# Latent projections among the last gate tiles, and state-space batches three and a half half-tiles apart

## What was changed

The 20 projection tiles now stand in the order 14 gates, three latents, gate, rotary key, gate. All engines walk through this one list, and TensorE's tiles alternate between two pairs of banks throughout. Batch `b` begins at half tile `7 * b // 2 + 2` in place of `4 * b + 2`; the last channel rows, the latent statistics and their broadcasts, and the last modulation each have a half tile of their own. The statistics and broadcasts use banks 6 and 4 to 5, and the first queries and keys use banks 4 to 7. Gates 14 and 15 go to two buffers `gst_late` in the place of the `w_ada` buffers.

```diff
@@ -96,7 +96,11 @@
 
     U_U = 0
     U_GATE = 4
-    U_CKV, U_CQ, U_KR = 20, 21, 23
+    U_CKV, U_CQ, U_KR = 18, 19, 22
+
+    TILES = ("gate",) * 14 + ("latent",) * 3 + ("gate", "rotary", "gate")
+    POSITION_OF = [p for p, kind in enumerate(TILES) if kind == "gate"]
+    GATE_OF = {p: n for n, p in enumerate(p for p, kind in enumerate(TILES) if kind == "gate")}
 
     LATENTS = ((2,), (0, 1))
...
         ada_acc = sb("ada_acc", [P, 1024])
+        place(0)
+        gst_late = sb("gst_late", [P, 2, SEQ])
         place(12)
...
+        def batch_start(b):
+
+            return 7 * b // 2
+
+        LAST_ROWS, LAST_MOD = 31, 33
...
+
+                for p in range(len(TILES)):
+                    projection_unit(p)
+                    for b in range(8):
+                        if batch_start(b) // 2 + 3 == p:
+                            ub_load(b)
+                    for q in range(2 * KT):
+                        if 7 * q // 8 + 2 == p:
+                            ada_pair(q)
...
                     if b:
-                        split_lo(pool, l, U_GATE + 2 * b)
+                        split_lo(pool, l, U_GATE + (2, 4, 5, 7, 9, 11, 12)[b - 1])
                     inputs()
-                    if b:
-                        split_lo(pool, l, U_GATE + 2 * b + 1)
+                    if b in (1, 3, 4, 5, 7):
+                        split_lo(pool, l, U_GATE + {1: 3, 3: 6, 4: 8, 5: 10, 7: 13}[b])
                     outputs()
-                for n in (U_CKV, U_CQ, U_CQ + 1):
-                    split_lo(pool, l, n)
-                split_lo(pool, l, U_KR, 0, KR)
+                for u in range(U_GATE + 14, U_HEAD):
+                    split_lo(pool, l, u, 0, KR if u == U_KR else PLAIN)
...
 
                 def s5_part(h):
 
-                    b, part = divmod(h - 2, 4)
-                    if part == 0 and b >= 2 and b % 2 == 0:
-                        gate_modulation(b // 2 - 1)
-                    if 0 <= b < 8:
-                        (batch_transposes, batch_states, batch_shifts, batch_outputs)[part](b)
-                    if part == 2 and b >= 2 and b % 2 == 0 and b < 8:
-                        channel_rows(b // 2 - 1)
+                    for b in range(8):
+                        part = h - batch_start(b) - 2
+                        if part == 0 and b >= 2 and b % 2 == 0:
+                            gate_modulation(b // 2 - 1)
+                        if 0 <= part < 4:
+                            (batch_transposes, batch_states, batch_shifts, batch_outputs)[part](b)
+                        if part == 2 and b >= 2 and b % 2 == 0:
+                            channel_rows(b // 2 - 1)
+                    if h == LAST_ROWS:
+                        channel_rows(3)
+                        wait(pe, toe_ready, l, 8)
+                        latent_squares(0)
+                    elif h == LAST_ROWS + 1:
+                        wait(pe, yt_ev, l, 8)
+                        latent_scale(0)
+                    elif h == LAST_MOD:
+                        gate_modulation(3)
+                    elif h == LAST_MOD + 1:
+                        latent_squares(1)
+                    elif h == LAST_MOD + 2:
+                        wait(pe, lat_rb_ready, l, 1)
+                        latent_scale(1)
...
-                for t in range(2 * KT):
-                    unit_ready(pe, l, U_GATE + t)
-
-                    wait(pe, z_act, l, 2 * t + 2 if t < 2 else 7 + t)
-                    for half in range(2):
-                        half_unit(U_GATE + t, 2 * (t % 2), half)
-                        if t == 1 and half == 0:
-                            wait(pe, z_act, l, 8)
-                        s5_part(2 * t + half)
-
-
-                def latent_unit(u):
-                    unit_ready(pe, l, u)
-                    for half in range(2):
-                        half_unit(u, 2 * (u - U_CKV), half)
-                        if u < U_CQ + 1:
-                            s5_part(32 + 2 * (u - U_CKV) + half)
-
...
-                            last = pe.matmul(ps[:, 2 * side, t:t + 1], lat_sq[:, a, t * P:(t + 1) * P], mean_col[:, :],
+                            last = pe.matmul(ps[:, 6, side * TT + t:side * TT + t + 1], lat_sq[:, a, t * P:(t + 1) * P], mean_col[:, :],
...
-                        last = pe.matmul(ps[:, 2 * side + t // 4, (t % 4) * P:(t % 4 + 1) * P],
+                        last = pe.matmul(ps[:, 4 + t // 4, (t % 4) * P:(t % 4 + 1) * P],
...
-                wait(pe, z_act, l, 7 + 2 * KT)
-                latent_unit(U_CKV)
-                wait(pe, z_act, l, 8 + 2 * KT)
-                latent_unit(U_CQ)
-                channel_rows(3)
-                latent_squares(0)
-                wait(pe, yt_ev, l, 8)
-                latent_unit(U_CQ + 1)
-                latent_scale(0)
-                latent_squares(1)
-                latent_scale(1)
-                wait(pe, toe_ready, l, 8)
-                wait(pe, y_gelu, l, 8)
-                wait(pe, mod_ready, l, 4)
-                latent_unit(U_KR)
+                for p, kind in enumerate(TILES):
+                    unit_ready(pe, l, U_GATE + p)
+
+                    if p < 2:
+                        wait(pe, z_act, l, 2 * p + 2)
+                    elif TILES[p - 2] == "gate":
+                        wait(pe, z_act, l, 9 + GATE_OF[p - 2])
+                    else:
+                        wait(pe, lat_sq_ready, l, U_GATE + p - 2 - U_CKV + 1)
+                    for half in range(2):
+                        half_unit(U_GATE + p, 2 * (p % 2), half)
+                        if p == 1 and half == 0:
+                            wait(pe, z_act, l, 8)
+                        s5_part(2 * p + half)
...
                 wait(pe, lat_ready, l, 3)
+                wait(pe, mod_ready, l, 4)
                 for t in range(2):
-                    queries(QE, 0, t, t)
+                    queries(QE, 0, t, 4 + t)
                 for t in range(2):
-                    keys(0, t, 2 + t)
+                    keys(0, t, 6 + t)
                 wait(pe, kr_done, l, 2)
+                wait(pe, z_act, l, 8 + 2 * KT)
...
+                def gate(t):
+                    wait(act, unit_used, l, U_GATE + POSITION_OF[t] + 1)
+
+                    if t >= 2:
+                        wait(act, gst_spilled[t % 2], l, 16 * (t // 2))
+                    if t == GST_LATE:
+
+                        wait(act, ada_used, l, 4 * KT)
+                    b = 2 * (POSITION_OF[t] % 2)
+                    dst = (gst_late if t >= GST_LATE else gst)[:, t % 2, :]
+                    act.activation(dst, pair(b), ACT.Sigmoid).then_inc(z_act.sem, 1)
+                    wait(act, z_act, l, 9 + t)
+                    act.dma_start(gate_dram[t], dst).then_inc(gst_spilled[t % 2].sem, 16)
+
+                for p in range(len(TILES)):
+                    s5_part(2 * p)
+                    if 2 * p == LAST_ROWS + 1:
+                        latent_scale(0)
+                    if 2 * p == LAST_MOD + 1:
+                        latent_rms(1)
+                    u = U_GATE + p + 2
+                    split_hi(act, l, u, 0, KR if u == U_KR else HEAD if u >= U_HEAD else PLAIN)
+                    if 2 * p == LAST_ROWS + 1:
+                        latent_hi(0)
+                    if TILES[p] == "latent":
+                        latent(U_GATE + p - U_CKV)
+                    if 2 * p == LAST_MOD + 1:
+                        latent_scale(1)
+                    if TILES[p] == "rotary":
+                        latent_hi(1)
+                        latent_hi(2)
+                    if TILES[p] == "gate":
+                        gate(GATE_OF[p])
+                    s5_part(2 * p + 1)
+                    if 2 * p + 1 == LAST_ROWS:
+                        latent_rms(0)
...
-                gate_modulation(3)
-                wait(dve, mod_ready, l, 4)
-                dve.scalar_tensor_tensor(a2[:, :], mod[:, 4, :], 1.0, pcol[:, ROW_N2:ROW_N2 + KT], ALU.add, ALU.mult)\
-                    .then_inc(a2_ready.sem, 1)
-
...
-                for s in range(2):
-                    wait(dve, gst_spilled[s], l, 16 * KT)
-
                 def latent_rms(side):
                     wait(dve, lat_std, l, side + 1)
                     dve.reciprocal(rstd[:, side, :], std[:, side, :]).then_inc(lat_rstd.sem, 1)
@@ -2089,8 +2107,15 @@
 
                 latent_rms(0)
                 latent(0)
+                gate_modulation(3)
+                wait(dve, mod_ready, l, 4)
+                dve.scalar_tensor_tensor(a2[:, :], mod[:, 4, :], 1.0, pcol[:, ROW_N2:ROW_N2 + KT], ALU.add, ALU.mult)\
+                    .then_inc(a2_ready.sem, 1)
+                for side in gst_spilled:
+
+                    wait(dve, side, l, 16 * (GST_LATE // 2))
+                latent_lo(0)
                 latent_rms(1)
-                latent_lo(0)
                 latent(1)
...
```

(42 more changed lines are left out.)

## What the kernel has to compute

```python
for l in range(DEPTH):                                    # DEPTH = 2, SEQ = D_MODEL = 1024
    ...
    h = rms_norm(x, norm1_g[l]) * (1.0 + sc1) + sh1
    z = h @ w_in[l]
    u, cq_in, ckv_in, kr_in, gate_a, gate_b = jnp.split(z, split_pts, axis=-1)   # 512, 256, 128, 32, 1024, 1024
    y_a = s5_mixer(u, ...) @ w_a_out[l]                   # 32 groups, 64 states, 16 channels each
    y_b = mla_mixer(cq_in, ckv_in, kr_in, ...) @ w_b_out[l]   # norms cq_in and ckv_in; q, k, v from them; rotary kr_in
    merged = jax.nn.sigmoid(gate_a) * y_a + jax.nn.sigmoid(gate_b) * y_b
    x = x + g1 * (merged @ w_out[l])
    ...                                                   # SwiGLU feed-forward
```

## Where the time went without the edit

| | |
|---|---|
| median of the runs | 3465.75 us |
| the runs | 3465.4, 3465.75, 3468.68 us |
| profiled execution, its own time | 3466.75 us |
| span of the profile | 3464.9 us |
| PE (matmul) busy | 3226.9 us, 93% |
| DVE (VectorE) busy | 1667.2 us, 48% |
| ACT (ScalarE) busy | 1013.7 us, 29% |
| POOL (GpSimd) busy | 974.6 us, 28% |
| PE in the chain that ended last | 86% |

### Its profile

How to read it: one execution, slowest core, us unless ns; L and a number is a source line. 1 busy time by engine, 2 the same in 40 slices (tenths; PEclk the granted TensorE clock), 3 DMA queues, 4 the chain that set the end, 5 groups by cost and what they waited for, 6 DMA issues and landing times.

```text
span 3464.9 us, 42628 instructions
## 1 busy us (share of the span) xinstructions
PE 3226.9 (93%) x15640; PEld 2704.1 (78%) x15640; DVE 1667.2 (48%) x1859; ACT 1013.7 (29%) x1387; POOL 974.6 (28%) x543
## 2 busy tenths in 40 slices
PE   2799989999889999999989998999988999999997
PEld 1788879987668887888788887898766778877875
DVE  7778628765452222222378772787455132222223
ACT  1323237762121111111132333677212211111112
POOL 2265322222222222221236541132232212212212
PEclk6899989999989999999999998999998999999998
DMA  5355410013531111111135451011353111111111
GB/s 162 142 163 155 129 51 15 23 47 127 164 75 54 48 43 48 48 42 48 43 123 165 136 155 58 11 26 35 121 170 86 43 49 48 42 48 48 43 48 55
DMA packets 280231, 272.13 MB, mean 79 GB/s; under 512 B 68574, under 2 KB 234636, under 8 KB 278796
## 3 DMA queue, kind: packets, MB, share of 16 engines
q1 hardware_dynamic: 273452, 228.21, 22.0%
q10 hardware_dynamic: 6624, 41.95, 3.3%
HBM read 226.00 MB, written 44.11 MB: 78 GB/s over the span
## 4 chain that ended last, share of the span: by engine, by line
PE 86%; DVE 5%; issue 4%; ACT 2%; DMA 1%; POOL 1%; SPq 1%; DVEq 0%; ACTq 0%; POOLq 0%
PE ps L512 22%; PE ps L515 21%; PE ps L514 21%; PE ps L1268 3%; PE ps L1252 2%; PE ps L1257 2%; PE ps L1256 2%; PE ps L1289 2%; PE ps L1288 2%; DVE ada_acc L1790 2%; PE ps L1054 1%; PE ps L1055 1%; PE ps L1056 1%; DMA ada_raw<-in_w_ada 1%; PE ps L1087 1%
## 5 line engine op out<-in xcount | busy, mean ns | idle before, releaser
L497 POOL TENSOR_TENSOR wlo<-raw,whi 128x1024 fp32r<-128x1024 f32 (+3 forms) x290 | 544.6, 1886 | 2057.7 <-ACT whi L489 2056.8
L489 ACT ACTIVATE whi<-raw 128x1024 fp32r<-128x1024 f32 (+3 forms) x290 | 242.7, 859 | 1825.4 <-PE ps L515 1754.6
L512 PE MATMUL ps<-h_hi,whi 128*128 128x512 f32 x2048 | 655.8, 401 | 24.3 <-DVE h_lo L1886 10.1
L514 PE MATMUL ps<-h_lo,whi 128*128 128x512 f32 x2048 | 646.9, 397 | 0.0
L515 PE MATMUL ps<-h_hi,wlo 128*128 128x512 f32 x2048 | 646.6, 397 | 0.0
L512 PEld LDWEIGHTS ps<-h_hi,whi 128*128 128x128 f32 x2048 | 383.5, 190 | 111.5 <-POOL wlo L497 11.1
L514 PEld LDWEIGHTS ps<-h_lo,whi 128*128 128x128 f32 x2048 | 389.0, 190 | 92.8
L515 PEld LDWEIGHTS ps<-h_hi,wlo 128*128 128x128 f32 x2048 | 388.0, 189 | 91.9
L2228 DVE TENSOR_TENSOR silu<-silu,ps 128x1024 f32<-128x1024 f32 x44 | 53.8, 1222 | 830.4 <-PE ps L515 809.3
L2240 DVE SCALAR_TENSOR_TENSOR x_sb<-ps,mod,x_sb 128x1024 f32<-128x1024 f32 x176 | 223.9, 1281 | 216.9 <-PE ps L515 216.9
L512 PE MATMUL ps<-hid_hi,whi 128*128 128x512 f32 x704 | 223.3, 398 | 6.5 <-DVE x_sb L2240 6.5
(11 more groups left out here) (290 smaller groups left out, 4955.9 us busy)
## 6 DMA issues: line engine op xcount, KB each, us to landing
ada_raw<-in_w_ada SPq DMA_DIRECT2D x112, 512.0 KB, 4.2
raw<-in_w_in SPq DMA_DIRECT2D x92, 256.0 KB, 3.7
raw<-in_w_gate SPq DMA_DIRECT2D x88, 256.0 KB, 3.2
raw<-in_w_up SPq DMA_DIRECT2D x88, 256.0 KB, 3.3
raw<-in_w_down SPq DMA_DIRECT2D x88, 256.0 KB, 2.9
gate_scratch<-gst ACTq DMA_DIRECT2D x32, 512.0 KB, 3.4
gl<-gate_scratch SPq DMA_DIRECT2D x32, 512.0 KB, 4.2
xs_scratch<-x_sb ACTq DMA_DIRECT2D x2, 4096.0 KB, 12.4
```

The source lines that it names most:

```text
L489: last = act.activation(dst(whi[:, s, :]), src(raw[:, s, :]), ACT.Copy)
L497: last = pool.tensor_tensor(dst(wlo[:, s, :]), src(raw[:, s, :]), dst(whi[:, s, :].bitcast(F32)), ALU.subtract)
L512: pe.matmul(o, w_h, x_h, start=first, stop=False)
L514: pe.matmul(o, w_h, x_l, start=False, stop=False)
```

## Forecast, written ahead of the run

TensorE was taken to set the pace from gate tiles to first scores. Savings of 4.3 + 3 + 1.5 + 2 = 10.8 us a layer, 21.6 in two, less 1.6 for new waits, gave 3445.75 us, range 3437 to 3459.

## On the chip

Slower: a run takes 1.7% more time than it did.

The kernel after the change takes 3527.12 us (3523.76 to 3528.82, 4 runs), beside 3466.64 us for the kernel before: a ratio of 1.0173, interval 1.0155 to 1.019. It is outside the forecast range of 3437 to 3459 us and on the other side. The profiled execution has a span of 3524.1 us. PE is busy for 3230.7 us, where it was 3226.9 us: no work was added, and TensorE stands longer.

A forecast was written before the change was run, and what follows sets the result against it.

The forecast's parts named there:

- It runs the same 20 tiles and 8 batches: TensorE, gate tiles to first scores: its work is the same in either kernel; only idle and slowed stretches can change.
- The latent tail: Three small TensorE waits at last channel rows and latent statistics hide behind gate tiles: 4.3 us saved a layer.
- The wait before the first scores: TensorE's 9.3 us wait, tied to the rotary key, mostly stays: estimated 7.3 us, 2 us saved a layer.
- The clock lost behind those waits: Slowed TensorE matmul pairs, squares and second broadcast regain clock: 3 us plus 1.5 of 2.5 us a layer.
- Small new waits: Allowance given back from the 21.6 us saving of two layers: 1.6 us.
- The strongest way to the other side: VectorE and GpSimd late in closer batches, TensorE stalling and losing clock: near 3478 us; slower overall given 0.06.
- The other terms: Savings in small waits, clock and wait before first scores: 10.8 us a layer, 21.6 in two.

## Looking back

### Why the prediction was wrong

The main cause of the measured 3527.12 us (before 3466.64) is the order of SyncE's list of loads. The change moved the 16 pairs of `w_ada` loads one to three positions earlier. Pairs 1 and 9 thereby came ahead of the input loads (`ub`) of state-space batches 0 and 4. A pair waits for VectorE to free its buffers, and everything behind it in the list waits too. TensorE stood 67.2 us for batch inputs over 12 waits, 50.3 us of it in the four long ones at batches 0 and 4 of the two layers. With those two pairs alone issued one position later, behind these inputs, the changed kernel took 3471.4 us; with those two pairs alone pulled ahead of them in the old kernel, that kernel went from 3467.04 to 3520.65 us. Step by step:

- **"It runs the same 20 tiles and 8 batches, so only its idle and slowed stretches can change."** Right: PE busy 3230.7 us against 3226.9 us.
- **The latent tail, spread among gate tiles, gives back 4.3 us of small waits a layer.** Right. All three waits (2.8, 0.9, 0.6 us) are gone in both layers, hidden behind a half tile each.
- **The wait before the first scores shrinks from 9.3 to 7.3 us.** Nearly: it is 7.65 us. The key is ready earlier, but ScalarE first evicts the last gate (520.09 to 521.09 us), and GpSimd's subtractions (2.36, 2.34 and 2.48 us) still follow one after another.
- **The clock lost behind those waits comes back, 4.5 us a layer.** Right in the kernel after: in both layers the 32 one-column products of the second squares took 3.63 us, before 4.44 and 4.86 us, and the broadcast behind them 1.95 us in place of 3.78. It is not certain: with the batch inputs one position earlier the same products took 4.71 us in the first layer, and the pairs of matmuls behind them went at 0.85 us for five pairs.
- **"Small new waits", 1.6 us in all.** This term failed. It was 67.2 us of waits on `ub`, and slowed matmuls behind the long ones (after the wait of 16.49 us, some five pairs at 0.85 us in place of 0.47). I had costed the move of the batches on TensorE, VectorE and GpSimd, and had not followed SyncE's list, where the diff changes the places of the pairs against the inputs. The rows to see it were there: in the kernel before, VectorE's second product, which frees a buffer, ends at 199.27 us, and the first `ub` goes out at 180.78 us, ahead of the loads that wait for it. The eight short waits, 17 us of the 67.2, are part of the same failed term, but not of the two pairs: with the two pairs put back, 19.8 us of short waits were left.
- **The strongest way to the other side: VectorE and GpSimd late in closer batches, 3478 us.** Named the wrong mechanism. With all pairs one position later, at the same close spacing, TensorE waited once for VectorE, 3.3 us, in two layers.

The other terms were near the mark in sum. With all pairs one position later the changed kernel took 3449.41 us beside 3466.18 us, 16.8 us less, where their sum was 21.6 us. In its profiled execution, one of its faster ones, the stage from the first gate tile to the first scores was 8.8 us shorter than before in the first layer, which has the 3.3 us wait, and 11.8 us in the second, where 10.8 us each had been forecast. A part of the gain needs the weight tiles as well as the inputs ahead of the pairs: with the inputs alone moved one position earlier the kernel took 3461.37 us. ScalarE then stood up to 13.9 us for weight tiles and evicted late, and TensorE stood 9 us for its evictions; with all pairs later both kinds of wait are gone.

### What to carry to other kernels

When a change moves work on a compute engine, write down the list of the issuing engine too, and for each load name what it waits for and what stands behind it. A load that waits for a consumer to free its buffer belongs behind every load that the same consumer's work depends on, even by way of another engine; here one position for two pairs of loads decided 56 us. A shorter distance between stages may also shorten the lead of every load that is bound to a position: with the order of before restored for those two pairs, short waits of 19.8 us stayed, which the old kernel did not have.

### What the runs showed of the hardware

- A load's own time said nothing of its delay. In this stage, first layer, `ub` landed a median of 5.5 us after its issue in the changed kernel and 5.3 us with the two pairs pulled ahead in the old one, while TensorE waited up to 16.49 us for it.
- The same one-column products kept or lost the clock from one layer to the next. With the inputs one position earlier the 32 products of the second squares took 4.71 us in the first layer, where the granted clock was 0.69 of the full 2.4 GHz from 450 to 460 us, so for a part of that time at the lower level of 1.2 GHz. In the second layer of the same execution they took 3.63 us, as in both layers of the kernel after. What tips it was not tested.
- VectorE's four scans of a batch took 1.37 us in some batches and 3.99 to 5.17 us in others. In the first layers of five of the kernels, 40 batches, GpSimd was busy for at most 0.23 us during each of the 15 short ones, and for 3.31 to 5.04 us during each of the 25 long ones. With all pairs one position later the scans that began at 226.16 us took 5.17 us, with GpSimd busy for 5.04 us of it, and TensorE's one wait for VectorE followed. No run changed GpSimd's work alone, so that it is the cause is not shown.
